# Another order of ring slots for the dense SwiGLU weights of a two-layer hybrid decoder

## The diff under test

The order in which the ring's slots are visited is replaced, and dense blocks use the same order: for the first six pairs of blocks the slots are the same as before (1, 2, 4, 3, 6, 5); from pair 6 (block 12) on the position is (pair - SHORT) mod 6 in place of pair mod 6. With 54 blocks SHORT is 3: pairs 6, 7 and 8 take the slots of pairs 3, 4 and 5, pairs 9, 10 and 11 those of pairs 0, 1 and 2, and from pair 12 on each takes that of six pairs earlier, as before. The slots written out for the attention weights are renamed so that they keep their places in the new order.

```diff
-RING = [3, 6, 5, 1, 2, 4, 0]
+RING = [1, 2, 4, 3, 6, 5, 0]
...
-DSLOTS = [1, 2, 4, 3, 6, 5]
+DSLOTS = RING[:6]
...
 NB = len(BLOCKS)
+SHORT = (NB // 2 - 1 - 5) % 6
...
 def block_place(m):
     n = m // 2
     if n == NB // 2 - 1:
         return 0, m % 2
-    return DSLOTS[n % 6], m % 2
+    return DSLOTS[n if n < 6 else (n - SHORT) % 6], m % 2
...
-                  ("q", 1): [ring_r[RING[5]][:, i * BS:(i + 1) * BS] for i in range(2)],
-                  ("o", 0): [ring_r[RING[4]][:, i * BS:(i + 1) * BS] for i in range(2)],
-                  ("o", 1): [ring_r[RING[1]][:, i * BS:(i + 1) * BS] for i in range(2)]}
+                  ("q", 1): [ring_r[5][:, i * BS:(i + 1) * BS] for i in range(2)],
+                  ("o", 0): [ring_r[6][:, i * BS:(i + 1) * BS] for i in range(2)],
+                  ("o", 1): [ring_r[2][:, i * BS:(i + 1) * BS] for i in range(2)]}
```

## What the kernel has to compute

```python
def swiglu(h, w_gate, w_up, w_down):
    return (jax.nn.silu(h @ w_gate) * (h @ w_up)) @ w_down

def reference(x, ...):
    h = x
    h = h + gated_deltanet(rms_norm(h, a_norm[0]), ...)                  # layer 0
    h = h + swiglu(rms_norm(h, ffn_norm[0]), dense_w_gate[0],            # 1024 x 3584
                   dense_w_up[0], dense_w_down[0])
    k_sh, v_sh = shared_kv(h, kv_norm, kv_w, k_norm)                     # layer 1
    h = h + sliding_window_attention(rms_norm(h, b_norm[0]), k_sh, v_sh, b_w_q[0], ...)
    return h + moe_swiglu(rms_norm(h, ffn_norm[1]), moe_router[0], moe_w_gate[0], ...)
```

## Where the time went without the edit

| what | value |
|---|---|
| median of 3 runs | 1482.29 us (1482.09 to 1483.18) |
| profiled execution, its own time | 1482.09 us |
| its span | 1480.3 us |
| TensorE matmul busy | 1466.3 us, 99% |
| VectorE, ScalarE busy | 1251.1 us (85%), 976.5 us (66%) |
| granted TensorE clock | 0.999 of full speed |
| TensorE's waits between 215 and 440 us, as listed | 1.3 us, one wait, for GpSimd |
| VectorE in-place subtraction of the dense blocks | 54 times, 2385 ns each |
| HBM, mean over the span | 327 GB/s |

### Profiler output for the unedited kernel

How to read it: one execution, slowest core, us unless ns; L and a number is a source line. 1 busy time by engine, 2 the same in 40 slices (tenths; PEclk the granted TensorE clock), 3 DMA queues, 4 the chain that set the end, 5 groups by cost and what they waited for, 6 DMA issues and landing times.

```text
span 1480.3 us, 20251 instructions
## 1 busy us (share of the span) xinstructions
PE 1466.3 (99%) x7852; PEld 1224.9 (83%) x7852; DVE 1251.1 (85%) x1091; ACT 976.5 (66%) x873; POOL 154.2 (10%) x103
## 2 busy tenths in 40 slices
PE   9999999999999999999999999999999999999998
PEld 7999988888787788888888888888888888888886
DVE  5977776799789698989889889898898898988985
ACT  4554544566565577777777777687777677777773
POOL 0480100120231000000000000000000000000000
PEclk9999999999999999999999999999999999999999
DMA  8359965966636299999999999999999999999990
GB/s 285 115 189 242 329 238 167 309 250 228 240 102 225 92 400 392 397 383 393 397 382 393 394 356 396 386 368 380 381 381 371 385 388 359 393 384 358 394 356 30
DMA packets 195560, 466.58 MB, mean 315 GB/s; under 512 B 6059, under 2 KB 6351, under 8 KB 195498
## 3 DMA queue, kind: packets, MB, share of 16 engines
q1 hardware_dynamic: 184656, 434.31, 78.7%
q0 software_dynamic: 10352, 30.98, 8.2%
q10 hardware_dynamic: 490, 0.42, 0.1%
HBM read 458.86 MB, written 24.67 MB: 327 GB/s over the span
## 4 chain that ended last, share of the span: by engine, by line
PE 93%; issue 3%; DVE 2%; POOL 1%; ACT 1%; ACTq 0%; DVEq 0%; POOLq 0%
PE bank L1805 14%; PE bank L1807 14%; PE bank L1806 14%; PE bank L1790 7%; PE bank L1792 7%; PE bank L1791 7%; PE bank L936 4%; PE bank L1023 2%; PE bank L1027 2%; PE bank L1028 2%; PE bank L1029 2%; PE bank L1358 1%; PE bank L1360 1%; PE bank L1359 1%; PE bank L1498 1%
## 5 line engine op out<-in xcount | busy, mean ns | idle before, releaser
L3101 DVE TENSOR_TENSOR ring_r<-ring,buf_r 128x2048 fp32r<-128x2048 f32 x336 | 751.2, 2284 | 28.0 <-ACT buf_r L2303 28.0
L2303 ACT ACTIVATE buf_r<-ring 128x2048 fp32r<-128x2048 f32 x336 | 629.3, 1914 | 51.3 <-PE bank L1792 43.4
L1805 PE MATMUL bank<-ring_r,buf_r 128*128 128x512 f32 x896 | 354.5, 396 | 0.3 <-DVE buf_r L3221 0.3
L1807 PE MATMUL bank<-buf_r,buf_r 128*128 128x512 f32 x896 | 349.6, 390 | 0.0
L1806 PE MATMUL bank<-buf_r,buf_r 128*128 128x512 f32 x896 | 349.0, 389 | 0.0
L1807 PEld LDWEIGHTS bank<-buf_r,buf_r 128*128 128x128 f32 x896 | 168.0, 188 | 35.9
L1806 PEld LDWEIGHTS bank<-buf_r,buf_r 128*128 128x128 f32 x896 | 168.6, 188 | 33.6
L1805 PEld LDWEIGHTS bank<-ring_r,buf_r 128*128 128x128 f32 x896 | 168.3, 188 | 33.7 <-DVE buf_r L3221 0.4
L1790 PE MATMUL bank<-ring_r,buf_r 128*128 128x512 f32 x440 | 172.8, 393 | 0.1
L1792 PE MATMUL bank<-buf_r,buf_r 128*128 128x512 f32 x440 | 171.5, 390 | 0.0
L1791 PE MATMUL bank<-buf_r,buf_r 128*128 128x512 f32 x440 | 171.2, 389 | 0.0
(11 more groups left out here) (411 smaller groups left out, 2017.9 us busy)
## 6 DMA issues: line engine op xcount, KB each, us to landing
ring<-in_moe_w_gate SPq DMA_DIRECT2D x56, 2048.0 KB, 10.0
ring<-in_moe_w_up SPq DMA_DIRECT2D x56, 2048.0 KB, 10.4
ring<-in_moe_w_down SPq DMA_DIRECT2D x56, 2048.0 KB, 10.3
ring<-in_a_w_in SPq DMA_DIRECT2D x8, 2048.0 KB, 9.9
ring<-in_dense_w_down SPq DMA_DIRECT2D x14, 1024.0 KB, 6.3
ring<-in_dense_w_gate SPq DMA_DIRECT2D x12, 1024.0 KB, 7.4
ring<-in_dense_w_up SPq DMA_DIRECT2D x12, 1024.0 KB, 9.4
weight_sums<-in_dense_w_gate POOLq DMA_DIRECT2D x8, 1024.0 KB, 10.2
```

What stands on the lines that cost most here:

```text
L1805: pe.matmul(o, xh, low[:, c], start=k == 0, stop=False)
L1807: ins = pe.matmul(o, xh, high[:, c], start=False, stop=k == KT - 1)
L2303: act.activation(HB[m % NHB], half_words(m, U_MOE), ACT.Copy).then_inc(m_wh, 1)
L3101: dve.tensor_tensor(half_low(m, U_MOE), half_words(m, U_MOE), HB[m % NHB], ALU.subtract).then_inc(m_wl, 1)
```

## Forecast, written ahead of the run

TensorE, busy for 99% of the span, was taken to bound the kernel. The kernel before, its wait and VectorE's lost lead summed as 1482.3 + 9.6 + 1.5 = 1493.4 us, range 1488.0 to 1500.0.

## Timing with the edit

Run time went up by 2.4%.

The kernel with the new slot order took 1517.85 us (median of 4 runs, 1517.00 to 1521.02) against 1482.19 us for the kernel before (median of 4): ratio 1.0243, 95% interval 1.0225 to 1.0261. That is 35.7 us slower; the prediction was 1493.4 us, range 1488.0 to 1500.0. The profiled execution took 1517.6 us, its span is 1515.8 us against 1480.3 us, so 35.5 us have to be found.

A forecast was written before the change was run, and what follows sets the result against it.

The forecast's parts named there:

- what makes the loads late: Ring's load queue: pairs 6 to 8 reuse slots three pairs back, and block 18 stands behind block 17 in one queue.
- the issue times: Ring's load queue: block 17 issued at the twelfth used block, 261.10; block 18 at about 261.5 instead of 233.90, 27.6 us later.
- no idle time later: TensorE after the late blocks: later loads stand at the same distance as before, so the delay is not taken up.
- the wait itself: TensorE before block 13: its low part is ready at 276.6 against 267.0, a wait of 9.6 us.
- the price of the landing: Load of block 18, beside accumulating transfers into weight_sums: 10.5 us from issue, so it lands at 272.0.
- the choice of the wait that ends last: TensorE at block 13: waits for that block's low part; the earlier pair was done 11 us ahead of TensorE before.
- VectorE's work from there to what TensorE waits for: VectorE after block 18 lands: sum of blocks 14 and 18, then block 13's low part, 4.6 us.
- when TensorE comes to that wait: TensorE's start of block 13, at about 267.0, with 5.44 us per plain block.
- the further loss: VectorE at the mixed blocks: it starts them without its lead and loses about 1.5 us more.

## Looking back

### Why the prediction was wrong

**The main cause of the 35.7 us.** Three loads go out late, and TensorE waits once, for 33.5 us, for a product that VectorE's program has behind the work on these weights. The dense weights are loaded as blocks of 1 MB, two (a pair) to a slot. For blocks 12 to 17 the new order reuses a slot three pairs back instead of six, so block 17 may be loaded only after twelve used blocks, at 261.1 us. Blocks 18 and 19, whose slot has been free since 211 us, stand behind it in the one queue and moved from 233.9 and 239.3 to 261.6 and 262.2. There they met the accumulating transfers and landed at 284.5 and 287.5. VectorE's program has its sum of blocks 14 and 18 (`second_sum(0)`) next, which waits for them. Behind it, in order, stand the low parts of blocks 13 and 14 (what is left of a weight when its rounded high part is taken off), the sum of blocks 15 and 17 (`fourth_sum(0)`) and a product of gate and up, and TensorE waited 33.5 us for that product. The other 2.0 us of the span's 35.5 are the lower clock behind the wait. With 18 and 19 issued early, the accumulating transfers moved away and VectorE's products placed apart from the late sums, the kernel took 1481.4 us against 1481.9 before, with the slots of the change untouched: that shows the cause. What these three edits would do to the kernel before was not tried; from 215 to 440 us its TensorE has but one wait to lose, of 1.3 us.

**Right: what makes the loads late, and the issue times.** The prediction read from the diff that the distance shrinks to three for pairs 6 to 8, that block 17 would be issued at the twelfth used block and that block 18, free long before, would stand behind it: its issue, forecast for about 261.5, came at 261.60. That TensorE has no idle time later to take up the delay was right too: every later load stands 35.8 us later, and the end 35.5.

**Wrong: the wait itself, 9.6 us against 33.5.** Two steps failed, the price of the landing and the choice of the wait that ends last. The second is in two terms of the sum, and the three terms add up to the miss:

| step | predicted | measured | part of the miss |
|---|---|---|---|
| last transfer that `second_sum(0)` needs lands | 272.0 | 287.6 | 15.6 |
| VectorE's work from there to what TensorE waits for | 4.6 | 9.7 | 5.1 |
| when TensorE comes to that wait | 267.0 | 263.8 | 3.2 |
| wait of TensorE | 9.6 | 33.5 | 23.9 |

*The landing.* The prediction gave block 18 10.5 us from issue to landing, after a median of 10.2 us for three loads of the kernel before. These took 5.0, 10.2 and 10.5 us, and only the second of them ran beside accumulating transfers. The same view had five more loads, all issued while such transfers were in flight, at medians of 13.6 and 13.1 us (kernel before, 240 to 290 us):

```profile
ring<-in_dense_w_up SPq DMA_DIRECT2D x3, 1024.0 KB, 13.6
...
ring<-weight_sums SPq DMA_DIRECT2D x2, 1024.0 KB, 13.1
```

A single price was also the wrong kind of term. While the accumulating transfers lasted, the queue of loads moved 1 MB in 8 us: block 16, still on its way, landed at 268.6, 17 at 276.5 and 18 at 284.5, 22.9 us after its issue. With these transfers moved away 18 took 7.6 us, and block 19 landed at 272.0, the very time that had been predicted for a landing beside them; TensorE's wait fell to 17.8 us and the kernel's time to 1502.6 us. How the two kinds of traffic share the DMA engines is seen in one microsecond of the kernel after, from 262 to 263 us (queue, packets, MB, share of the 16 engines; q0 has GpSimd's transfers, q1 the loads):

```profile
q0 software_dynamic: 64, 0.13, 70.6%
q1 hardware_dynamic: 63, 0.13, 38.8%
```

The packets go in equal number and have equal size, but an accumulating one keeps an engine 1.8 times as long. The Trainium skill's page "DMA: Bandwidth & Descriptors", section "Queues, rings and completion order", says that each DMA engine takes turns between the queues that have work for it, a packet at a time; the 64 and 63 packets agree with that.

Besides, the sum waits for block 19 as well as 18, since both halves of a slot count on one semaphore and the wait counts the whole pair: 3.1 us of the 15.6. The same page of the Trainium skill, section "Why a DMA increments its semaphore by 16 and not by 1", warns that with two transfers in flight on one semaphore a wait for the first one's count can pass before it has fully landed, on the other's increments. So the wait for the pair isn't simply to be shortened to the count of its first half; no run here tried a second semaphore.

*What TensorE waits for.* The prediction took the low part of block 13 as the first thing that comes late, with a lead of 11 us before the change. TensorE's program also waits in the middle of block 12 for a product of VectorE, a product without any late weight, which stands behind `second_sum(0)`, two low parts and `fourth_sum(0)`. It was ready at about 262.8 before the change, and TensorE comes to it at 263.8: a lead of about 1 us. With the two products moved ahead of the sum, TensorE waited 25.5 us for the low part of block 13 instead, and the kernel took 1512.6 us.

*A second late block was hidden.* The prediction took block 17's late issue only as what holds up 18. With 18 and 19 issued early the kernel still took 1500.8 us: `fourth_sum(0)` waits for block 17 until 276.6, and TensorE 15.7 us.

**Wrong in kind, about right in size: the further loss.** The prediction gave 1.5 us for VectorE going on without its lead. VectorE made TensorE wait no second time; instead the clock cost 2.0 us (35.5 less 33.5), so this term came near by luck. The windows of the kernel after show it:

```profile
270.00:280.00 10.00, 0.00 (x0) 0.00 (x0) 0.00 (x0) 0.00 (x0) 0.00 (x0) 0.50 1.10 262
280.00:290.00 10.00, 0.00 (x0) 0.00 (x0) 2.36 (x2) 0.00 (x0) 0.00 (x0) 0.50 1.05 385
290.00:300.00 10.00, 2.72 (x6) 2.15 (x7) 10.00 (x6) 1.91 (x1) 0.00 (x0) 0.50 0.41 154
300.00:310.00 10.00, 10.00 (x43) 7.90 (x42) 4.29 (x5) 4.02 (x3) 0.00 (x0) 0.91 0.02 6
```

(columns: stretch, us, busy time and count of PE, PEld, DVE, ACT, POOL, then the granted clock, DMA share and GB/s). While TensorE was idle the granted clock fell to 0.50, which is 1.2 GHz of 2.4, and its first matmuls after the wait started 0.43 us apart instead of 0.23 (298.07, 298.50, 298.93 against 302.80, 303.03, 303.26); from 302.5 us on the clock was 1.00 again. The Trainium skill's page "TensorE: Matmul & The Clock Gate", section "Part 1: The HAM clock gate", tells of just these two levels, and the trace agrees.

### What to carry to other kernels

When a ring's reuse distance shrinks for a few loads, follow the whole queue: a load whose slot is long free still goes out behind the one that has to wait, and lands at the price of all that is in flight then, its own queue in front of it included (here 8 us for each MB), not at the median of a quieter time. Then follow the in-order program of the engine that waits for it, and ask of everything behind the wait, not only of the operation that uses the late data, when it is due; the smallest of those leads (here 1 us beside 11 us) is the one that counts. Taking one cause away at a time can hide a second one under the first, so the account is closed only by a run that takes all of them away.

### What was not expected of the hardware

Accumulating transfers slow plain loads far more than their bytes suggest. By packets taken in turn, plain transfers beside the loads would leave them half of the 400 GB/s that the engines move without accumulating ones, 200 GB/s (an estimate; no run tried it). Here the loads kept half of 262 GB/s, 131. The kernel after shows both ends. From 255 to 256.5 us, with accumulating packets alone, the engines were fully busy (listed at 111.2%) and moved half as much as with loads alone (412 GB/s from 211 to 212 us in the run with blocks 18 and 19 issued first):

```profile
DMA packets 150, 0.31 MB, mean 205 GB/s; under 512 B 0, under 2 KB 0, under 8 KB 150
```

With both kinds in flight they moved 262 GB/s (the window 270 to 280 above), and 404 GB/s from 282 to 283 us, when hardly an accumulating packet was left.

The same three loads of 1 MB issued together took 15.4, 22.9 and 25.3 us beside them, and 5.0, 7.6 and 9.8 us without.
